# Three passes of the output projection, the norm of more tiles between its matmuls, and a later branch

## The edit

The projection takes three passes (tiles 0 to 3, 4 and 5, 6 and 7). A third weight slot lies where ring slots are, each pass begins with the three chunks that the pass before left in the slots, and 18 chunks are loaded instead of 14. The pieces of tiles 0 to 5 are spread over the 32 tile steps of the second and third passes, by a count of 43 pieces in 31 steps, so that some steps take two. The first seven loads of expert weights, issued after the first pass before, are issued when the pieces are done. The combine weights (`comb`, `wsp`) are computed after `build_P(0)`, the branch stands after `oprep(0)`, and the small routing tiles lie where `hid` is.

```diff
+    woslot.append(R3.alloc([128, 16, 256], BF16, at=16384))
...
-    rt_small = [R3.alloc([128, 8, 16], F32) for _ in range(7)]
+    rt_small = [R3.alloc([128, 8, 16], F32, at=off_hidend - 4096 + i * 512) for i in range(7)]
...
+    h2f_b = R3.alloc([128, D], F32, at=0)
+    h2Tf_b = R3.alloc([128, 16, 128], F32, at=8192)
...
+    wo_seq = list(range(8)) + [0, 1, 2, 3, 4] + [5, 6, 7, 0, 1]
+    wo_at = {}
+
+    def load_wo(s):
+        if wo_seq:
+            n = wo_seq.pop(0)
+            wo_at[n] = s
+            prog.add("sp", lambda e: e.dma_start(out=woslot[s].rearrange("p a b -> p (a b)"), in_=wobf_d[n]),
+                     reads=[B_convo[3 if n < 4 else 7]], writes=[B_wo[s]], dsem=S_wo[s])
+    load_wo(0)
+    load_wo(1)
...
+    load_wo(2)
...
-    for t in range(4):
-        side.append(lambda t=t: part1(t, h2f_a, B_h2f_a))
+    for t in range(6):
+        hf, Bhf, hT_, BhT_ = (h2f_a, B_h2f_a, h2Tf_a, B_h2Tf_a) if t < 4 else (h2f_b, B_h2f_b, h2Tf_b, B_h2Tf_b)
+        if t == 4:
+            side.append(lambda: barrier([B_h2f_a], B_h2[4:6]))
+        side.append(lambda t=t, hf=hf, Bhf=Bhf: part1(t, hf, Bhf))
...
-        else:
-            side.append(lambda: None)
...
+    nside = len(side)
+    slot_no = [0]
...
-    for pas in range(2):
+    for pas, (t_lo, t_hi) in enumerate(((0, 4), (4, 6), (6, 8))):
         nb = 8 if pas == 0 else 4
         for ci in range(8):
-            cg = ci if pas == 0 else (ci + 6) % 8
-            s = ci % NWO
-            for t4 in range(4):
-                t = pas * 4 + t4
+            cg = (ci + (0, 5, 2)[pas]) % 8
+            s = wo_at[cg]
+            for t in range(t_lo, t_hi):
...
-                if pas == 1 and side:
-                    side.pop(0)()
-            if pas == 1 or ci < 6:
-                load_wo()
+                if pas >= 1:
+                    slot_no[0] += 1
+                    while side and nside - len(side) < slot_no[0] * nside / 31.0:
+                        side.pop(0)()
+            if ci < 5:
+                load_wo(s)
             if pas == 0 and ci < 4:
                 load_x1_tile(4 + ci)
-        if pas == 0:
-            prog.add("pool", lambda e: e.tensor_copy(out=flag_m[0:1, 0:1], in_=x1[0:1, 7, 0:1]),
-                     reads=[B_x1[7]], writes=[B_flag])
-            for i in range(7):
-                load_slice(i)
-    barrier(B_merged + [B_h2f_a, B_h2Tf_a], B_h2f + B_h2Tf + B_h2[4:8])
-    part1(4, h2f[0], B_h2f[0])
     while side:
         side.pop(0)()
-    for t in range(4, 8):
+    barrier([B_wo[2], B_h2f_b, B_h2Tf_b], B_ring[0:7])
+    for i in range(7):
+        load_slice(i)
+    barrier(B_merged + [B_h2Tf_a], B_h2f + B_h2Tf + B_h2[6:8])
+    part1(6, h2f[0], B_h2f[0])
+    for t in range(6, 8):
...
-    dv(lambda e: e.tensor_tensor(out=dsl, in0=sl, in1=l1.to_broadcast([128, 8, 4]), op=ALU.subtract))
...
-    dv(lambda e: e.tensor_copy(out=wv[:, :, :, 2], in_=r2), R_, W_)
-    S_y = new_sem()
-    B_y = Buf("y")
-    prog.branch_at(flag_i[0:1, 0:1], B_flag)
...
+    build_P(0)
+    dv(lambda e: e.tensor_tensor(out=dsl, in0=sl, in1=l1.to_broadcast([128, 8, 4]), op=ALU.subtract))
...
+    dv(lambda e: e.tensor_copy(out=wv[:, :, :, 2], in_=r2), R_, W_)
+    barrier([B_rts, B_wsp], [b for bb in B_hid for b in bb])
+    gather(0)
+    oprep(0)
+    S_y = new_sem()
+    B_y = Buf("y")
+    prog.branch_at(flag_i[0:1, 0:1], B_flag)
...
-    build_P(0)
-    gather(0)
-    oprep(0)
```

More of the change, by code:

```diff
@@ L1098, in build_program @@
     woslot = [R3.alloc([128, 16, 256], BF16) for _ in range(NWO)]
-    B_wo = [Buf("wo%d" % i) for i in range(NWO)]
-    S_wo = [new_sem() for _ in range(NWO)]
+    woslot.append(R3.alloc([128, 16, 256], BF16, at=16384))
+    B_wo = [Buf("wo%d" % i) for i in range(3)]
+    S_wo = [new_sem() for _ in range(3)]
     assert R3.off <= R3.size
-    barrier(all_attn_bufs, B_merged + B_sga + B_sgb + B_tmul + B_wo)
+    barrier(all_attn_bufs, B_merged + B_sga + B_sgb + B_tmul + B_wo[0:2])
     first = [True]
@@ L1179, in build_program @@
     B_L = Buf("L")
-    rt_small = [R3.alloc([128, 8, 16], F32) for _ in range(7)]
-    B_rts = Buf("rts")
     assert R3.off <= off_wo + 3 * 8192
@@ L1205, in build_program @@
     B_ss2l = [Buf("ss2_%d" % t) for t in range(8)]
+    rt_small = [R3.alloc([128, 8, 16], F32, at=off_hidend - 4096 + i * 512) for i in range(7)]
+    B_rts = Buf("rts")
     assert R3.off <= R3.size, (R3.off, R3.size)
@@ L1216, in build_program @@
     B_h2f_a, B_h2Tf_a = Buf("h2fa"), Buf("h2Tfa")
-    barrier(B_gs + B_sga + B_sgb + B_tmul, B_ring + [B_gbc2])
+    h2f_b = R3.alloc([128, D], F32, at=0)
+    h2Tf_b = R3.alloc([128, 16, 128], F32, at=8192)
+    B_h2f_b, B_h2Tf_b = Buf("h2fb"), Buf("h2Tfb")
+    barrier(B_gs + B_sga + B_sgb + B_tmul, B_ring + [B_gbc2, B_wo[2], B_h2f_b, B_h2Tf_b])
     barrier(B_attn_swa + B_attn_moba, B_h2 + [B_h2f_a, B_h2Tf_a])
     barrier(all_attn_bufs, [B_wr] + B_LT + [B_L, B_comb, B_M, B_pos, B_ones, B_wsp, B_flag, B_rts] + B_ss2l + B_sg + B_wsl)
[L1220 to L1228, removed]
-    load_wo()
-    load_wo()
+    wo_seq = list(range(8)) + [0, 1, 2, 3, 4] + [5, 6, 7, 0, 1]
[8 more added lines that the diff above has]
+    load_wo(1)
     prog.add("sp", lambda e: e.dma_start(out=gbc2, in_=gffn_bc[:, :]), writes=[B_gbc2], dsem=S_gbc2)
@@ L1281, in build_program @@
     side = []
-    for t in range(4):
-        side.append(lambda t=t: part1(t, h2f_a, B_h2f_a))
+    for t in range(6):
[3 more added lines that the diff above has]
+        side.append(lambda t=t, hf=hf, Bhf=Bhf: part1(t, hf, Bhf))
         if t:
-            side.append(lambda t=t: router(t - 1, h2Tf_a, B_h2Tf_a, 6))
-        else:
-            side.append(lambda: None)
+            hp, Bhp = (h2Tf_a, B_h2Tf_a) if t <= 4 else (h2Tf_b, B_h2Tf_b)
+            side.append(lambda t=t, hp=hp, Bhp=Bhp: router(t - 1, hp, Bhp, 6))
         for q4 in range(4):
-            side.append(lambda t=t, q4=q4: part2(t, q4, h2f_a, B_h2f_a, h2Tf_a, B_h2Tf_a, 4 + q4 % 2))
+            side.append(lambda t=t, q4=q4, hf=hf, Bhf=Bhf, hT_=hT_, BhT_=BhT_: part2(t, q4, hf, Bhf, hT_, BhT_, 4 + q4 % 2))
         if t:
             side.append(lambda t=t: router_back(t - 1, 7))
-    side.append(lambda: router(3, h2Tf_a, B_h2Tf_a, 6))
-    side.append(lambda: router_back(3, 7))
+    side.append(lambda: router(5, h2Tf_b, B_h2Tf_b, 6))
+    side.append(lambda: router_back(5, 7))
+    nside = len(side)
+    slot_no = [0]
     ob2 = [0]
-    for pas in range(2):
+    for pas, (t_lo, t_hi) in enumerate(((0, 4), (4, 6), (6, 8))):
         nb = 8 if pas == 0 else 4
         for ci in range(8):
-            cg = ci if pas == 0 else (ci + 6) % 8
-            s = ci % NWO
-            for t4 in range(4):
-                t = pas * 4 + t4
+            cg = (ci + (0, 5, 2)[pas]) % 8
+            s = wo_at[cg]
+            for t in range(t_lo, t_hi):
                 bank = ob2[0] % nb
@@ L1331, in build_program @@
             part2(t, q4, h2f[i2], B_h2f[i2], h2Tf[i2], B_h2Tf[i2], q4)
-        if t >= 5:
+        if t >= 7:
             router(t - 1, h2Tf[1 - i2], B_h2Tf[1 - i2], 4 + (1 - i2))
-        if t >= 6:
-            router_back(t - 2, 6 + i2)
     router(7, h2Tf[1], B_h2Tf[1], 5)
@@ L1415, in build_program @@
              reads=[B_ps[0], B_M], writes=[B_pos])
-    dv(lambda e: e.tensor_tensor(out=dsl, in0=sl, in1=l1.to_broadcast([128, 8, 4]), op=ALU.subtract))
[L1417 to L1435, removed]
-    dv(lambda e: e.tensor_copy(out=wv[:, :, :, 2], in_=r2), R_, W_)
-    S_y = new_sem()
-    B_y = Buf("y")
-    prog.branch_at(flag_i[0:1, 0:1], B_flag)
-    barrier(B_wo + B_merged + [B_gbc2, B_wr, B_L, B_rts, B_wsp] + B_LT + B_h2f + B_h2Tf,
-            B_X + [b for bb in B_Y for b in bb] + B_O + [B_P] + [b for bb in B_hid for b in bb] +
-            [B_wr] + B_LT + [B_L, B_rts])
+    barrier(B_wo + B_merged + [B_gbc2, B_wr, B_L, B_rts] + B_LT + B_h2f + B_h2Tf,
+            B_X + [b for bb in B_Y for b in bb] + B_O + [B_P])
     pb = [0]
@@ L1586, in down @@
             combq.extend([lambda n=n, tg=tg: combine(n, tg) for n in range(4) for tg in range(4)])
+    build_P(0)
+    dv(lambda e: e.tensor_tensor(out=dsl, in0=sl, in1=l1.to_broadcast([128, 8, 4]), op=ALU.subtract))
+    prog.add("act", lambda e: e.activation(out=ex, in_=dsl, func=AF.Exp), reads=[B_rts], writes=[B_rts])
+    dv(lambda e: e.tensor_reduce(out=sumg, in_=eg, axis=AX.X, op=ALU.add))
+    dv(lambda e: e.reciprocal(out=gp, in_=sumg))
+    dv(lambda e: e.tensor_tensor(out=exm, in0=ex, in1=msk, op=ALU.mult))
+    dv(lambda e: e.tensor_reduce(out=den, in_=exm, axis=AX.X, op=ALU.add))
+    dv(lambda e: e.reciprocal(out=fac, in_=den))
+    dv(lambda e: e.tensor_tensor(out=fac, in0=fac, in1=gp, op=ALU.mult))
+    dv(lambda e: e.tensor_tensor(out=wexp, in0=exm, in1=fac.to_broadcast([128, 8, 4]), op=ALU.mult))
+    dv(lambda e: e.tensor_tensor(out=comb.rearrange("p t (g e) -> p t g e", e=4),
+                                 in0=ohg.unsqueeze(3).to_broadcast([128, 8, 4, 4]),
```

(11 more changed lines are left out.)

## What the kernel has to compute

```python
merged = jax.nn.sigmoid(gate_a) * y_a + jax.nn.sigmoid(gate_b) * y_b
x = x + merged @ w_out                       # output projection, 2048 x 2048
h = rms_norm(x, g_ffn)
grp_prob = jax.nn.softmax((t @ w_router_group).astype(jnp.float32), axis=-1)
g_p, g_i = lax.top_k(grp_prob, 1)            # top-1 of 4 groups
...
e_p, e_i = lax.top_k(jax.nn.softmax(sel_logits, axis=-1), TOPK_IN_GROUP)   # top-2 of 4 experts
w = g_p * (e_p / jnp.sum(e_p, axis=-1, keepdims=True))
...
combine = jnp.sum(jax.nn.one_hot(expert_id, N_EXPERTS, dtype=jnp.float32) * w[..., None], axis=1)
hid = jax.nn.silu(jnp.einsum('td,edf->tef', t, w_gate_e)) * jnp.einsum('td,edf->tef', t, w_up_e)
out = jnp.einsum('tef,efd->td', hid * combine[:, :, None].astype(hid.dtype), w_down_e)
```

## The kernel as it stood

| | before |
|---|---|
| time, median of 3 runs | 1895.05 us (1894.25 to 1897.78) |
| profiled execution: own time / span of the slowest core | 1893.52 / 1892.0 us |
| TensorE busy (share of the span) | 1645.7 us (87%) |
| VectorE / ScalarE busy | 820.6 / 744.8 us |
| TensorE busy in 1308 to 1334 us, granted clock | 18.34 of 26.00 us, 0.87 |
| TensorE busy in 1334 to 1362 us, granted clock | 8.49 of 28.00 us, 0.71 |
| TensorE busy in 1450 to 1891 us, granted clock | 394.51 of 441.00 us, 0.98 |

### One profiled run, no edit

How to read it: one execution, slowest core, us unless ns; L and a number is a source line. 1 busy time by engine, 2 the same in 40 slices (tenths; PEclk the granted TensorE clock), 3 DMA queues, 4 the chain that set the end, 5 groups by cost and what they waited for, 6 DMA issues and landing times.

```text
span 1892.0 us, 30763 instructions; the slowest of 8 cores (1872.1 to 1892.0 us)
## 1 busy us (share of the span) xinstructions
PE 1645.7 (87%) x11223; PEld 1064.5 (56%) x11342; DVE 820.6 (43%) x1244; ACT 744.8 (39%) x1246; POOL 143.7 (8%) x283
## 2 busy tenths in 40 slices
PE   1878888988989898789999999898498899898995
PEld 1543445656656656444444446787375667666662
DVE  3754445444444344311212122243436466765775
ACT  4755556665666666751111110033322322223321
POOL 0010202002002100001111100000000010010100
PEclk9877789999999999999999999999799999999997
DMA  9679996996996999158897862921159699698896
GB/s 251 184 96 115 109 122 90 116 111 81 114 115 80 114 120 126 60 112 124 131 134 115 131 100 96 232 92 44 25 119 241 160 214 238 171 217 201 203 238 215
DMA packets 57084, 263.09 MB, mean 139 GB/s; under 512 B 10464, under 2 KB 10720, under 8 KB 49312
## 3 DMA queue, kind: packets, MB, share of 16 engines
q0 software_dynamic: 27168, 152.06, 58.7%
q1 hardware_dynamic: 29760, 108.96, 17.6%
HBM read 404.65 MB, written 73.40 MB: 253 GB/s over the span
## 4 chain that ended last, share of the span: by engine, by line
PE 72%; DVE 9%; ACT 7%; issue 6%; DMA 4%; SPq 1%; DVEq 0%; ACTq 0%
PE psum L1117 12%; PE psum L586 11%; PE psum L1530 11%; PE psum L1122 6%; PE psum L1566 5%; PE psum L607 5%; PE psum L1305 5%; PE psum L933 4%; PE psum L915 3%; PE psum L1552 3%; DMA arena<-wbf 2%; PE psum L1465 2%; DVE arena L1474 2%; ACT arena L546 2%; DMA arena<-wobf 1%
## 5 line engine op out<-in xcount | busy, mean ns | idle before, releaser
L586 PE MATMUL psum<-arena 128*128 128x512 bf16 (+1 forms) x1029 | 280.6, 405 | 5.6 <-issue 3.3
L1530 PE MATMUL psum<-arena 128*128 128x256 bf16 x2048 | 244.8, 273 | 2.7 <-DMA arena<-wbf 2.7
L1530 PEld LDWEIGHTS psum<-arena 128*128 128x128 bf16 x2048 | 200.5, 98 | 53.2 <-issue 4.9
L1117 PE MATMUL psum<-arena 128*128 128x512 bf16 x1001 | 224.7, 379 | 1.2
L926 ACT ACTIVATE arena<-psum 128x512 bf16<-128x512 f32 x352 | 196.1, 593 | 31.4 <-PE psum L915 30.8
L933 PE MATMUL psum<-arena 128*128 128x256 bf16 x832 | 162.3, 277 | 33.8 <-ACT arena L923 25.9
L586 PEld LDWEIGHTS psum<-arena 128*128 128x128 bf16 x1072 | 107.3, 103 | 109.2 <-issue 53.5
L1117 PEld LDWEIGHTS psum<-arena 128*128 128x128 bf16 x1024 | 100.2, 98 | 120.6
L915 PE MATMUL psum<-arena 78*128 78x256 bf16 x832 | 163.1, 277 | 0.0
L559 DVE SCALAR_TENSOR_TENSOR arena<-psum,arena 64x512 bf16<-64x512 f32 (+3 forms) x121 | 89.4, 739 | 161.8 <-ACT arena L556 104.2
L1555 DVE TENSOR_TENSOR arena<-psum,arena 128x1024 f32<-128x1024 f32 x128 | 153.9, 1222 | 7.4 <-PE psum L1552 0.9
(11 more groups left out here) (152 smaller groups left out, 1807.4 us busy)
## 6 DMA issues: line engine op xcount, KB each, us to landing
wbf<-wexp POOLq DMA_DIRECT2D x108, 512.0 KB, 43.1
arena<-wbf SPq DMA_DIRECT2D x108, 512.0 KB, 12.4
arena<-wexp POOLq DMA_DIRECT2D x84, 512.0 KB, 10.7
arena<-win POOLq DMA_DIRECT2D x58, 512.0 KB, 10.1
arena<-xs SPq DMA_DIRECT2D x24, 1024.0 KB, 8.7
arena<-wobf SPq DMA_DIRECT2D x14, 1024.0 KB, 6.5
wobf<-wo POOLq DMA_DIRECT2D x8, 1024.0 KB, 63.1
arena<-wup POOLq DMA_DIRECT2D x16, 512.0 KB, 12.9
```

The source lines that it names most:

```text
L586: prog.add("pe", lambda e, k=k: e.matmul(PS(bank, 0, n), lhsT=wslot[s][:, k, :], rhs=src[:, k, lo:lo + n], start=(k == 0), stop=(k == 15)) ...
L1117: prog.add("pe", lambda e, k=k, bank=bank, wt=wt, tl=tl: e.matmul(PS(bank), lhsT=wt[:, k, :], rhs=hTo[:, k, tl:tl + 512], start=(k == 0), ...
L1530: prog.add("pe", lambda e, k=k, f=f, bank=bank, Wv=Wv: e.matmul(PS(bank, f * 256, f * 256 + 256), lhsT=Wv[:, k, :], rhs=X[:, k, e4 * 256:( ...
```

## On the chip

Change in run time: -0.51%.

With the change the kernel took 1885.11 us in the median of 5 runs (1883.38 to 1886.2). The ratio to the kernel before is 0.9949, 95% interval 0.9937 to 0.9961; of 1895.05 us that is 9.7 us.

The account below looks back on a forecast made before the run. TensorE was taken to bound the kernel where the change acts, except in three places; -15.4 + 12 - 7 - 3 = -13.4 us, all on the path, gave 1881 us, 8 times in 10 between 1873 and 1888.

Parts of the forecast that it names:

- Two tiles' norm, transposes and router leave the serial tail behind the projection: Serial tail after the output projection (35.4 us): two of its four tiles go into the filler, saving 15.4 us.
- Their pieces cost 12 us between the matmuls: Projection matmuls: two routers at 7.4 us and transposes at an estimated 4 to 5 come back as TensorE work, 12 us.
- Weight waits and the lower clock behind them leave the projection: Output projection: third weight slot and moved expert loads take about 6 of 6.2 us of waits plus some clock, 7 us.
- Late branch and combine weights: Routing algebra: combine weights (5.25 us) overlap the gather's first matmuls, saving 3 us; the branch's 3.52 us only moves to TensorE.
- The experts only shift: Expert stage behind the changed stage: it should only shift; no gain or cost counted.
- The way to the other side: Twelve two-piece projection steps hold TensorE for evictions, 1.5 us each, 18 us; time about 1900 us; slower 0.04.

## Review

### Why the total came near, and which terms did not hold

The forecast was 1881 us, a gain of 13.4 us in the stage; 1885.11 us were measured, 9.7 us less than before by the ratio of 0.9949. **The main cause of the gain is not the exchange of tiles that gives the change its shape.** It is, first, that seven expert loads left the projection: moved behind the second pass in the kernel before, with nothing else changed but a one-element copy that goes with them, they shorten the projection from 141.7 to 134.8 us and the time to 0.9967. And second, the later branch and combine weights: put back alone in the changed kernel, they cost 4.1 us between the routing and the first expert (read from the trace; the ratio, 0.9954 against 0.9949, does not show them). Moving two more tiles' norm between the projection's matmuls gave nothing: it took 16.3 us from the tail and added 16.6 to the projection, 5.1 of them a stall of its own making.

1. *Two tiles' norm, transposes and router leave the serial tail behind the projection: 15.4 us.* Right. The tail went from 36.2 to 19.9 us on the mean of the cores, 16.3 us.
2. *Their pieces cost 12 us between the matmuls.* The price was right and the term still wrong: this is the step that failed. With the pieces of four tiles instead of six, one per step, the projection in three passes took 134.7 us, in the change 151.3, so the move cost 16.6 us for 16.3 saved. The spread by a count puts the first norm and the first transposes that need it into one step. TensorE waited 2.94 us there, the next 16 matmuls took 3.62 us (1.91 elsewhere), and the clock granted from 1219.4 to 1236 us was 0.79. Two empty pieces behind that norm brought the projection to 146.2 us, so 5.1 us of the term are this one place, and 11.5 us remain for two tiles, as forecast. The kernel before had one empty piece there.
3. *Weight waits and the lower clock behind them leave the projection: 7 us.* The size was right, the mechanism only half. The forecast credited a third slot and the loads' departure together. With the loads moved alone, two slots and two passes, the projection took 134.8 us; with three slots, three passes and the same pieces it took 134.7. For four tiles' pieces the slot adds nothing. Whether two slots would do for passes of two tiles was not tried, nor whether a third slot alone would have hidden the wait with the loads in their old place.
4. *Late branch and combine weights: 3 us.* Too low. To the start of P the change saves 9.0 us, and 3.9 come back up to the first expert, net about 5; with the two put back the same stretches say 4.1. The branch's wait did move to TensorE, 3.18 us between the last transpose and the first expert, as forecast. But VectorE's later evictions returned little: from the start of P to the transposes just ahead of the first expert (1343.39 to 1369.71) it was 26.3 us, in the kernel before (1360.92 to 1386.22) 25.3. Of the 5.25 us of combine work only about 1 came back, where 2.25 were counted.
5. *The experts only shift.* Not quite: they took 462.5 us instead of 460.7 on the mean of the cores, 1.8 more. The cause is open: the four kernels with three passes lie at 462.1 to 462.9, the two without at 460.0 and 460.7, and single cores differ by more than that within one kernel.
6. *The way to the other side: twelve steps that take two pieces hold TensorE for some 1.5 us each.* It does not exist as a rule. Between 1236.00 and 1314.60 us TensorE was busy for 78.15 of 78.60 us at clock 1.00, with eleven of those steps in it or just before it. Only the first step hurts, where the second piece needs the first one's result.

The terms as measured: -16.3 + 16.6 - 7.0 - 5.0 = -11.7 us in the stage (the stretches, added up, give -11.8), and +1.8 in the experts, -9.9 us. That this meets the 9.7 us of the times is in part chance: these are means over the cores, while the time is the slowest core's, and 1.9 us of the cores' mean gain lie ahead of the projection. The total lay near the forecast partly by luck: the stall (5.1 us too much) was more than half balanced by the branch (2 us) and the tail (1 us).

The clock after the stall agrees with the Trainium skill, "TensorE: Matmul & The Clock Gate", section "Part 1: The HAM clock gate": the throttled rate is the default, and activity lifts it. Here 16 matmuls of 256 columns took 3.62 us after the wait and 1.91 later, near the two levels of 1.2 and 2.4 GHz. The weights' wait agrees with the Trainium skill, "DMA: Bandwidth & Descriptors", section "Issuing engines are not separate DMA queues": loads issued from GpSimd and from SyncE run on the same 16 engines and interleave. Here TensorE waited 4.82 us for SyncE's chunk with GpSimd's seven loads under way, and 0 to 0.9 us with them moved.

### What to carry to other kernels

When filler work is spread by a count, look at the places where a piece needs the result of the one before it on another engine: two such pieces in one step made TensorE, which executes in order, lose 2.94 us in the wait and, where the clock fell behind it, 1.7 to 3.0 us more. Before building more buffers against a DMA wait, see what else was issued in the microseconds before it; to move seven early loads behind the second pass gave 6.9 us, as much as the same move together with a third slot and a third pass. And work moved from a serial tail between matmuls is paid at TensorE's price there: 16.3 us of tail cost 11.5 us even without the stall.

### What the runs showed of the hardware

A wait of only 2.94 us cost 5.1 us in all, the rest being matmuls at the lower clock behind it. But the clock does not always fall: in the execution with the combine weights and the branch put back, whose projection is the change's, all eight cores waited 2.94 us at this place, five then ran the next 16 matmuls in 3.48 to 3.58 us, and three ran them in 1.91 us. TensorE's timeline on core 0 and then on core 1:

```profile
1214.38 0.64 PE L1256 MATMUL psum<-arena 128*128 128x128 f32 x4 [2.94 <-DVE arena L1249]
1214.84 3.58 PE L1313 MATMUL psum<-arena 128*128 128x256 bf16 x16
...
1214.92 0.63 PE L1256 MATMUL psum<-arena 128*128 128x128 f32 x4 [2.94 <-DVE arena L1249]
1215.39 1.91 PE L1313 MATMUL psum<-arena 128*128 128x256 bf16 x16
```

From 1205 to 1240 us the granted clock was 0.95 on the five and 1.00 on the three, and the projection took 151.0 and 149.3 us; with two empty pieces behind the first norm, and no wait, it took 146.2 on the mean of the cores. So the wait costs 3.1 us and the lower clock 1.7, in the change on its slowest core 3.0 (152.3 us). The wait of 4.82 us in the kernel before fell into a stretch at a granted clock of 0.85.

At the branch the engines stood some 3 to 4 us: 3.52 and 3.64 us on VectorE where it lay ahead of P, 3.18 on TensorE and 4.38 on VectorE in the change. In the kernel before no row shows it on TensorE, which in that time waited 12.34 us for P.

```profile
1375.94 0.06 DVE L425 MEMSET arena<- 128x1 f32 x1 [4.38 <-issue]
```

This row of the change's timeline is VectorE behind the branch; the first expert's matmuls had been running since 1373.95, so these 4.38 us are on nobody's path.
